# Branch stage in two passes: all gates first, then the products, with the recurrent product as three rounded products

### What is the reference?

```python
o_attn = dilated_attention_mixer(q, k, v, positions)              # 1024 x 256
o_rwkv = rwkv7_mixer(r_r, r_k_, r_v, dw, da, dg, ...)             # 1024 x 1024
wb = w_branch[l]
merged = (jax.nn.sigmoid(g_attn) * (o_attn @ wb[:ATTN_OUT_WIDTH])
          + jax.nn.sigmoid(g_rwkv) * (o_rwkv @ wb[ATTN_OUT_WIDTH:]))
mix_out = merged @ w_out[l]
x = (x + gt1 * rms_norm(mix_out, norm_mix_post[l])).astype(x.dtype)

h = rms_norm(x, norm_ffn_pre[l]) * (1.0 + sc2) + sh2
f = jnp.square(jax.nn.relu(h @ w_ff1[l])) @ w_ff2[l]
x = (x + gt2 * rms_norm(f, norm_ffn_post[l])).astype(x.dtype)
```

### What does the change do?

In the branch stage all gate products come first and their sigmoids are kept for the whole width (the attention one in `merged`, the other in a tile of its own); then come the branch products. The recurrent branch product becomes three rounded products: GpSimd splits its weights chunk by chunk, and the recurrent output is fetched in 16 pieces through four slots, rounded by ScalarE and subtracted by VectorE into the places of the gates' input, which each half frees when its last gate product is done. In the first pair only the k projection stays at the end of the attention; r and v are made inside the first step of the pairs stage, between its other products, and ScalarE takes the key's square earlier there. Ahead of the feed-forward part, the loop edge (a block of its own) goes away, the first two up products are begun, seven eighths of each, among the last turns, and GpSimd's first split waits for the last residual row instead of the last product. The up products' first four go (tile 0, 1) on the first half, then on the second, and the first down products begin with tokens 512 on.

The diff, cut:

```diff
@@ -2306,16 +2305,12 @@
             early.pairs.load(sp, 0)
             sp.wait_ge(scores_done, 2 * N)
             early.pairs.load(sp, 1)
-            sp.wait_ge(early.done, 1)
-            early.pairs.load(sp, 2)
...
         @block.gpsimd
         def _(pool):
-            for n in range(3):
-                if n == 2:
-                    pool.wait_ge(early.done, 1)
+            for n in range(2):
                 early.pairs.split(pool, n)
-            pool.wait_ge(early.pairs.ready, 3)
+            pool.wait_ge(early.pairs.ready, 2)
...
-            for n in range(3):
-                pe.wait_ge(early.pairs.ready, n + 1)
-                if n == 0:
-                    pe.wait_ge(exp_done, 2 * N)
-                elif n == 1:
-                    pe.wait_ge(moved, before[N])
-                else:
-                    pe.wait_ge(out_moved, N)
-                    pe.wait_ge(lse_moved, N)
-                for h in range(2):
-                    mm = gemm(nc, k.bank(early_bank(n, h)), early.pairs.products(k, n, h))
-                mm.then_inc(early.done, 1)
+            pe.wait_ge(early.pairs.ready, 1)
+            pe.wait_ge(exp_done, 2 * N)
+            for h in range(2):
+                gemm(nc, k.bank(2 + h), early.pairs.products(k, 0, h))
...
-EARLY_GROUPS = 6
+EARLY_GROUPS = 2
...
-    out = []
-    for p in range(PAIRS):
+    k_first, r_first, v_first = J_ORDER
+    out = [(k_first, 0, 0, "dve"), (k_first, 1, 0, "dve"), (r_first, 0, 0, "dve")] + low_rank(0)
+    out += [(r_first, 1, 0, "dve"), (v_first, 0, 0, "dve"), (v_first, 1, 0, "dve")] + low_rank(1)
+    for p in range(1, PAIRS):
         for j in J_ORDER:
             out += [(j, half, p, "dve") for half in range(2)]
-        if p == 0:
-            out += low_rank(0)
         if p + 1 < PAIRS:
             out += low_rank(p + 1)
     return out
...
@@ -3312,9 +3303,13 @@
                     pair(it, fill)
                     fill(3 * 2 * KT)
                 elif it < 0:
+                    steps = project(0, 1)
+                    fill(KT)
                     low_rank(0, 0)
                     low_rank(0, 1)
+                    fill(KT)
                     key_norm(0)
+                    fill(2 * KT + 1)
...
@@ -3636,13 +3632,13 @@
                     keep_part(kx, 1, 0, f)
                     keep_part(kx, 1, 1, f)
                     low_sigmoids(0)
+                    key_square(f)
+                    key_scale(f)
                     decay(f)
                     growth(f)
-                    key_square(f)
-                    key_scale(f)
                     keep_part(rx, 0, 0, f)
+                    keep_part(rx, 0, 1, f)
                     key_root(f)
-                    keep_part(rx, 0, 1, f)
                     keep_part(vx, 2, 0, f)
                     keep_part(vx, 2, 1, f)
...
+        slots = [beyond + (8 + 9 * i) * kb for i in range(2)]
+        self.branch = [k.over(f"branch_weights_{i}", [P, 10, P], at, F32) for i, at in enumerate(slots)]
+        self.branch_low = [k.over(f"branch_weights_low_{i}", [P, KT, P], at + kb) for i, at in enumerate(slots)]
+        self.branch_high = [k.over(f"branch_weights_high_{i}", [P, KT, P], at + 5 * kb) for i, at in enumerate(slots)]
...
+        nc, s = self.k.nc, c % 2
+        value = self.branch[s][:, 2:10, :]
+        nc.gpsimd.tensor_copy(self.branch_high[s][:], value).then_inc(rounded, 1)
+        pool.wait_ge(rounded, c + 1)
+        nc.gpsimd.tensor_tensor(self.branch_low[s][:], value, self.branch_high[s][:], ALU.subtract).then_inc(done, 1)
+
...
+    of_attention_sig, of_rwkv_sig = merged, k.over("rwkv_gate_sigmoids", [P, KT, S], k.x_at, F32)
+    waiting = k.over("rwkv_out_arrived", [P, 4, HALF], post_at, F32)
+    GATES, LAST = 2 * KT, KT - 1
+    units = [(0, 0), (1, 0), (0, 1), (1, 1)] + [(c, half) for c in range(2, KT) for half in range(2)]
+    pieces = [(half, j) for half in range(2) for j in range(KT)]
...
+            def load_piece(q):
+                if q >= 4:
+                    sp.wait_ge(rwkv_split, q - 3)
+                half, j = pieces[q]
+                sp.dma_start(waiting[:, q % 4, :], part(k.kept_ort, j, half)).then_inc(rwkv_back[q % 4], 16)
+
+            gates.load(sp, 1)
             load_branch(0)
+            load_branch(1)
             for i in range(3):
                 sp.wait_ge(k.ort_away[i], 16 * len(range(i, PAIRS, 3)))
...
+            for q in range(4):
+                load_piece(q)
+            sp.dma_start(oat[:], k.kept_oat).then_inc(attention_back, 16)
+            for c in range(2, KT):
+                sp.wait_ge(gates_done, 2 * (c - 2) + 2)
+                gates.load(sp, c)
...
+                sp.sem_clear(s)
+            sp.wait_ge(gates_done, 2 * LAST)
+            gates.load_out(sp, w_out, 0)
+            gates.load_out(sp, w_out, 1)
+            for q in range(4, len(pieces)):
+                load_piece(q)
+            gates.load_out(sp, w_out, 2)
+            sp.wait_ge(rwkv_split, len(pieces))
             for i in range(2):
                 sp.dma_start(post[:, i, :], k.post_home[i].partition_broadcast(P)).then_inc(rows_here, 16)
             for c in range(2, KT):
-                sp.wait_ge(attention_done, 2 * (c - 2) + 2)
+                sp.wait_ge(attention_done, done_with(c - 2))
+                sp.wait_ge(branches_done, done_with(c - 2))
...
             gates.load_out(sp, w_out, 3)
+            sp.wait_ge(branches_done, 2 * KT)
             sp.dma_start(k.x_two[:], k.x_home).then_inc(k.x_back, 16)
...
+            def gate(n):
+                c, half = divmod(n, 2)
                 if half == 0:
                     pe.wait_ge(gates.split_done, c + 1)
+                if n >= 4:
+                    pe.wait_ge(sigmoids_ready, n - 3)
...
+            def room(m):
+                if m < 4:
+                    pe.wait_ge(sigmoids_ready, GATES - 3 + m)
+                else:
+                    pe.wait_ge(joined, m - 3)
+
+            def of_attention(m):
+                c, half = units[m]
+                if m == 0:
+                    pe.wait_ge(attention_back, 16)
+                pe.wait_ge(branch_here[c % 2], 16 * (c // 2 + 1))
+                gemm(nc, k.bank(2 * (m % 4)), [(gates.branch[c % 2][:, j, :], part(oat, j, half)) for j in range(2)]).then_inc(attention_done, 1)
+
+            def of_rwkv(m):
+                c, half = units[m]
+                pe.wait_ge(branch_split, c + 1)
+                pe.wait_ge(rwkv_split, KT * (half + 1))
+                gemm(nc, k.bank(2 * (m % 4) + 1), [((gates.branch_high[c % 2][:, j, :], gates.branch_low[c % 2][:, j, :]),
+                                                    (part(k.h_high, j, half), part(k.h_low, j, half)))
+                                                   for j in range(KT)]).then_inc(branches_done, 1)
+
+            for n in range(GATES):
+                gate(n)
+            for m in range(2 * LAST):
+                room(m)
+                of_attention(m)
+                of_rwkv(m)
+            for m in range(2 * LAST, 2 * KT):
+                room(m)
+                of_attention(m)
+            for m in range(2 * LAST, 2 * KT):
+                of_rwkv(m)
...
+            def branch(c):
+                pool.wait_ge(branch_here[c % 2], 16 * (c // 2 + 1))
+                if c >= 2:
+                    pool.wait_ge(branches_done, done_with(c - 2))
+                gates.split_branch(pool, c, branch_rounded, branch_split)
+
             for c in range(1, KT):
                 if c >= 2:
                     pool.wait_ge(gates_done, 2 * (c - 2) + 2)
                 gates.split(pool, c)
+                if c in (2, 3):
+                    branch(c - 2)
+            for c in range(2, KT):
+                branch(c)
...
+            def sigmoids(n):
+                c, half = divmod(n, 2)
                 act.wait_ge(gates_done, n + 1)
-                if n >= 2:
-                    act.wait_ge(added, n - 1)
-                for i in range(2):
-                    ins = nc.scalar.activation(sig[:, half, i, :], k.bank(4 * half + 2 + i), ACT.Sigmoid)
+                for i, sig in enumerate((of_attention_sig, of_rwkv_sig)):
+                    ins = nc.scalar.activation(part(sig, c, half), k.bank(2 * (n % 4) + i), ACT.Sigmoid)
                 ins.then_inc(sigmoids_ready, 1)
+
+            def round_piece(q):
+                half, j = pieces[q]
+                act.wait_ge(rwkv_back[q % 4], 16 * (q // 4 + 1))
+                act.wait_ge(gates_done, GATES - 1 + half)
+                nc.scalar.copy(part(k.h_high, j, half), waiting[:, q % 4, :]).then_inc(rwkv_rounded, 1)
+
+            for i in range(3):
+                act.wait_ge(k.ort_away[i], 16 * len(range(i, PAIRS, 3)))
+            for n in range(GATES - 1):
+                sigmoids(n)
+            for q in range(KT):
+                round_piece(q)
+            sigmoids(GATES - 1)
+            for q in range(KT, 2 * KT):
+                round_piece(q)
...
```

(132 more changed lines are left out.)

35 lines of the change are left out of this document (6 added, 29 removed).

### What does the profiler show before the change?

One profiled execution on the slowest core, in us unless ns is written; L12 is line 12 of the kernel. 1 busy time (PEld: TensorE's weight loads), 2 busy tenths in 40 slices (PEclk: granted clock), 3 DMA queues, 4 the chain that ended last, 5 costly groups with the idle time before them and its releaser, 6 DMA issues. The chain is left out here.

```text
span 4057.0 us, 67080 instructions
## 1 busy us (share of the span) xinstructions
PE 3732.6 (92%) x29334; PEld 2781.1 (69%) x29334; DVE 1713.3 (42%) x2986; ACT 1144.6 (28%) x2192; POOL 683.2 (17%) x232
## 2 busy tenths in 40 slices
PE   7799998998999899899779999997999989999998
PEld 5564666886655678778657777775566458787876
DVE  6645535446455454521754545544100143223143
ACT  1436333014363331202634444343000121001011
POOL 2110003111100121121011111110111013232321
PEclk9999899999998999999889999998999989999999
DMA  4131111211221112212110000000311211111112
GB/s 157 36 94 50 52 32 42 85 71 44 85 61 41 32 49 88 111 36 73 53 31 19 30 24 30 24 23 18 125 40 48 94 41 42 47 48 46 47 47 109
DMA packets 189956, 225.65 MB, mean 56 GB/s; under 512 B 20766, under 2 KB 167776, under 8 KB 186856
## 3 DMA queue, kind: packets, MB, share of 16 engines
q1 hardware_dynamic: 189672, 221.47, 16.5%
HBM read 188.89 MB, written 32.56 MB: 55 GB/s over the span
## 5 line engine op out<-in xcount | busy, mean ns | idle before, releaser
L193 POOL CAST weights_high<-weights_value 128x2048 fp32r<-128x2048 f32 x34 | 67.0, 1970 | 1286.1 <-DMA weights_value<-in_w_in_dram 688.0
L208 PE MATMUL banks<-h_high,weights_high 128*128 128x512 f32 x608 | 240.8, 396 | 8.0 <-PEq L820 5.1
L208 PE MATMUL banks<-h_high,weights_low 128*128 128x512 f32 x608 | 239.5, 394 | 0.0
L208 PE MATMUL banks<-ffn_in_high,ffn_weights_high 128*128 128x512 f32 x512 | 204.4, 399 | 14.1 <-PEq L75 14.1
L208 PE MATMUL banks<-ffn_in_low,ffn_weights_high 128*128 128x512 f32 x512 | 203.8, 398 | 0.0
L208 PE MATMUL banks<-ffn_in_high,ffn_weights_low 128*128 128x512 f32 x512 | 203.6, 398 | 0.0
L208 PE MATMUL banks<-ffn_weights_high,hidden_high 128*128 128x512 f32 x512 | 199.5, 390 | 3.1 <-ACT hidden_value L4180 3.1
L4180 ACT ACTIVATE hidden_value<-banks 128x512 f32<-128x512 f32 x64 | 38.3, 599 | 570.7 <-PE banks L208 570.7
L208 PE MATMUL banks<-ffn_weights_high,hidden_low 128*128 128x512 f32 x512 | 199.2, 389 | 0.0
L208 PE MATMUL banks<-ffn_weights_low,hidden_high 128*128 128x512 f32 x512 | 199.2, 389 | 0.0
L208 PE MATMUL banks<-h_high_again,pair_weights_high 128*128 128x512 f32 x384 | 178.1, 464 | 0.0
(11 more groups left out here) (469 smaller groups left out, 9053.7 us busy)
## 6 DMA issues: line engine op xcount, KB each, us to landing
ffn_weights_value<-in_w_ff_dram SPq DMA_DIRECT2D x32, 1024.0 KB, 5.3
weights_value<-in_w_in_dram SPq DMA_DIRECT2D x24, 1024.0 KB, 5.2
attention_scratch<-in_ada_w_dram SPq DMA_DIRECT2D x12, 1024.0 KB, 5.3
pair_weights_value<-in_w_in_dram SPq DMA_DIRECT2D x24, 512.0 KB, 3.9
ndow_weights_value<-in_w_in_dram SPq DMA_DIRECT2D x10, 1024.0 KB, 5.2
weights_value<-in_w_out_dram SPq DMA_DIRECT2D x8, 1024.0 KB, 5.4
gates_value<-in_w_in_dram SPq DMA_DIRECT2D x16, 512.0 KB, 5.2
first_mixed<-in_ada_w_dram SPq DMA_DIRECT2D x6, 1024.0 KB, 5.2
```

Of the source, the lines that this page charges most:

```text
L193: nc.gpsimd.tensor_copy(high, value).then_inc(rounded, 1)
L208: mm = nc.tensor.matmul(out, x, y, start=(first and i == 0 and j == 0), stop=(last and i == n - 1 and j == 2))
```

### How long did it take before?

| | |
|---|---|
| time, median of 3 runs | 4062.95 us (4058.68 to 4063.71) |
| profiled execution's own time, and its span | 4058.78 us, span 4057.0 us |
| TensorE busy | 3732.6 us, 92% of the span, 29334 matmuls |
| VectorE, ScalarE, GpSimd busy | 1713.3, 1144.6 and 683.2 us |
| mean granted TensorE clock | 0.963 of full speed |
| branch stage's matmuls in the trace | 2849.4 us to the output projection's start at 3171.2 us |

### Faster or slower?

The changed kernel takes 4010.47 us (median of 4 runs, 4007.0 to 4013.88) against 4062.19 us before (4 runs). The profiled execution took 4007.0 us with a span of 4005.2 us, 51.8 us less than before.

A forecast was written before the change was run, and what follows sets the result against it. TensorE was taken to bound the branch stage. Gains of 17 us there, 10 us in the first pair, 8 us ahead of the feed-forward part and 1 us from reordered down products made 36 us: 4027 us, range 4012 to 4044 us.

The forecast's parts named there:

- Branch stage: Recurrent products there: replacing 128 plain products by three rounded ones each saves 20 us, 17 us net after an allowance of 3 us.
- the seam between gates and products: In the branch stage: splitting a half must fit behind the last gate group, 11 us; 3 us allowed, chunk loads and splits included.
- First pair: Attention's end to pairs stage: moving r and v lets the stage start about 12 us earlier, 10 us net.
- The wait of VectorE at the stage's edge: Before the pairs stage: VectorE is held 12.98 us by r and v products; moving them starts the stage about 12 us earlier.
- the half of r: In the pairs stage: 5.6 us of work ahead of the first low-rank product, which waited some 4 us for weights anyway.
- Way into the feed-forward part: Ahead of the feed-forward part: later GpSimd subtraction and two up product groups begun in idle time, 8 us net.
- the reordered down products: In the feed-forward part: the new order of the down products gives 1 us.
- VectorE's last addition: Ahead of the feed-forward part: it took 4.56 us beside GpSimd's subtraction, whose move frees some 3 us.
- the up products begun early: Ahead of the feed-forward part: two groups, 42 matmuls, 10 us, fill TensorE's idle time but wait for the later split.
- The other side: In the branch stage: loads and splits of six weight chunks aren't hidden, some 8 us each, 48 us, ending at about 4075 us.

### Why was the prediction wrong in size and right in direction?

The main cause of the 51.7 us: TensorE has less to do and waits less in three places. By the two traces, whose spans differ by 51.8 us, the branch stage gave 22.2 us, the first pair 17.2 us and the way into and through the feed-forward part 15.5 us; the code ahead of them was 3.1 us slower in the later profile, by scatter. The largest single piece is the form of the recurrent product, 20.8 us. TensorE's busy time fell by 28.3 us (3732.6 to 3704.3 us), the rest is time in which it stood idle before. The forecast named the same three with 17, 10 and 9 us, so its mechanism was right. What failed is the step from gross to net in each: it took 3, 2 and some 5 us off for losses that did not come, and it had no term for the 2.8 us that VectorE lost to GpSimd ahead of the first pair's stage, nor for the loop edge.

**Branch stage: 17 us forecast, 22.2 us measured.** The price of the products was right: a plain 128 x 128 by 512 product took 0.86 us and three rounded ones 0.70 us, 20 us for 128. With the plain products put back in the new order the stage took 320.4 us instead of 299.6 us, 20.8 us, and the kernel 4033.12 us instead of 4010.47 us. The 3 us taken off for the seam between gates and products were wrong: TensorE waited for nothing between the first gate and the last product. The first half of the recurrent output was split 1.5 us before the gates ended, and the splits of the weight chunks, feared to stall the stage by 48 us, were hidden altogether. The Trainium skill ("FP8 and Floating Point Precision", section TensorE Precision Notes) says that a true 32-bit product goes through the array in four passes. An estimate by that page, with a rounded product as one pass, puts three rounded ones at three quarters of a plain one. The rows have them at 0.70 of 0.86 us, 0.81, so the measurement decides: a plain product cost 3.7 rounded ones here.

**First pair: 10 us forecast, 17.2 us measured.** With this part alone put back the kernel took 4029.07 us, 18.6 us more, and the stretch from the first product to the first gate product 820.1 us instead of 800.1 us. Three terms make 17.7 us up to the first recurrent product, of which 0.5 us was lost behind it.

- The wait of VectorE at the stage's edge fell by 12.6 us (12.98 to 0.34 us), as forecast.
- 2.8 us came from a term that the forecast did not have. Before, GpSimd's third weight split ran beside VectorE's last two attention operations, which took 1.94 and 3.31 us; without it they took 1.23 us each. The start of the stage after the first product moved from 34.0 to 18.5 us, the sum of both.
- The 2 us taken off for the half of r ahead of the stage's own first product, the low-rank one, turned into a gain of 2.3 us. That half was priced at 5.6 us and took 8.3 us, as the granted clock was only 0.67 over the stage's first 8 us, and the low-rank product came 4.6 us later in the stage. But the way from it to the first recurrent product fell from 35.1 to 28.2 us, 6.0 us of it ahead of the product for the key's norm (15.19 to 9.19 us).

The 6.0 us can be told apart. The two low-rank halves led to the running sums in 3.78 us instead of 5.58 us, which is 1.80 us: TensorE, kept busy by r and v, was at full clock (granted 1.00, the 2.4 GHz level) where it had stood at half (0.50) after idling. The sums took 3.03 us instead of 6.48 us, 3.45 us, as no GpSimd subtraction ran beside them. With ScalarE's key square alone put late again, 0.74 us came back (9.93 us). These add up to 5.99 us. While the square stands early the sums' length costs nothing: with an extra GpSimd subtraction beside them they took 5.19 us, and the norm still came after 9.18 us. So the sums and the square are shown by runs, apart from each other; that they add is shown by this sum and by no run of its own, and the clock's part rests on the rows alone. Behind the norm the way fell by 0.9 us only, although the norm's product took 1.88 us instead of 3.78 us: three VectorE operations of about 1.2 us each ran beside GpSimd there and took 2.06, 3.42 and 3.29 us, where before it was one, with 3.37 us.

**Way into the feed-forward part: 9 us forecast with the reordered down products, 15.5 us measured.** From the last projection product to the first down product the time fell from 120.1 to 105.8 us, 14.3 us. The forecast had 3 us for VectorE's last addition and 10 us for the up products begun early, and took some 5 us off, because the begun products would have to wait for the later weight split. They did not: the split ended at 3264.63 us, and they began at 3265.71 us behind the turns (the products that turn the token tiles). Without the begun products the stretch took 7.4 us longer and the kernel 4018.98 us; with the split released early again it took 3.8 us longer, as VectorE's addition grew from 1.22 to 4.57 us. The loop edge would be 1.8 us, from the wait that was left without it (4.84 instead of 6.67 us). TensorE's wait for ScalarE ahead of the first down product, 0.8 us, went with the reordered down products. These leave 0.5 us of the 14.3 us unassigned; neither the edge nor the orders were put back alone. From the first down product to the end it was 646.7 us before and 645.7 us after, the 1 us that was forecast for the reordered down products; but the runs with that code took 645.7 to 648.4 us there, so it is not clear of scatter.

**The other side** was priced at 48 us for loads and splits that aren't hidden, an end at 4075 us. None of it came.

### What carries over to other kernels?

A gain on an engine without gaps may be taken in full where the new work on other engines has a slack that can be counted: here 14.6 us of TensorE work per weight chunk (two units of 24 rounded and 2 plain products, 2 x (24 x 0.233 + 2 x 0.857)) against one load, 4.4 us to landing, and one split, 3.4 us on GpSimd. When work is moved, list what ran beside it at the old place, since engines that it slowed there get their time back: two VectorE operations gave 2.8 us and an addition 3.3 us here. Look at the new place too: a weight split and a product on GpSimd ran beside three other VectorE operations there. The matmuls placed in the first pair's waits also kept TensorE's clock up for the short products on that path: the norm's product took 1.88 us instead of 3.78 us.

### What did the runs show of the hardware?

- In these traces a VectorE operation with two operands in SBUF that started during a GpSimd subtraction lasted until that ended and then took about its own time: an addition of 1.22 us took 4.57 us and ended 1.1 us after the subtraction, and one running sum of about 0.26 us took 2.43 us beside a subtraction of 2.43 us. GpSimd lost time too: its subtraction beside the two attention operations took 3.25 us, and 2.38 us elsewhere. The Trainium skill ("SBUF — State Buffer", section Who interferes with whom) says so: such an instruction contends with a GpSimd instruction that reads SBUF, over a port pair that is an exclusive lock, and the issue order decides who blocks. The trace agrees.
- TensorE idled 7.13 us before the changed first-pair stage, and the granted clock was 0.67 over that stage's first 8 us and 1.00 after; before the change it was 0.50 over 24 us in which it was busy 8.83 us.
